# Keys in three chunks instead of four, grouped maxima products, and two output tiles begun during attention, in a two-layer decoder step

**Profile.** The page is one execution under the profiler, slowest core; times in us unless marked ns, Lnnn a source line. Parts: engine busy times, 40 slices in busy tenths (PEclk is TensorE's granted clock), DMA queues, the critical chain, the costliest instruction groups (busy, mean ns, idle before and its releaser), DMA issues.

```text
span 537.3 us, 10590 instructions; the slowest of 8 cores (532.0 to 537.3 us)
## 1 busy us (share of the span) xinstructions
PE 513.9 (96%) x4349; PEld 495.7 (92%) x4349; DVE 270.5 (50%) x577; ACT 198.5 (37%) x457; POOL 105.4 (20%) x162
## 2 busy tenths in 40 slices
PE   3989999999998999999999999999999999999993
PEld 3979999999965769999999999999999999999993
DVE  0046889433864662699988856757616000000004
ACT  0035321214507672578888756520034000001002
POOL 4005888307350003600000002100030000000210
PEclk9999999999999998999999999999999999999997
DMA  8699020101281073677777766699896898885971
GB/s 245 229 302 324 8 83 15 69 0 32 74 272 71 1 237 109 228 258 270 246 274 264 247 226 243 226 307 305 274 298 230 292 304 276 297 273 206 155 245 43
DMA packets 17921, 108.23 MB, mean 201 GB/s; under 512 B 2700, under 2 KB 4092, under 8 KB 5712
## 3 DMA queue, kind: packets, MB, share of 16 engines
q1 hardware_dynamic: 16560, 104.45, 59.0%
q0 software_dynamic: 1312, 3.09, 2.0%
HBM read 106.04 MB, written 1.50 MB: 200 GB/s over the span
## 4 chain that ended last, share of the span: by engine, by line
PE 91%; DMA 4%; DVE 3%; ACT 1%; issue 1%; SPq 0%; ACTq 0%; DVEq 0%
PE PS L693 39%; PE PS L709 16%; PE PS L710 7%; PE PS L722 6%; PE PS L723 6%; PE PS L724 6%; DMA RINGW<-in_w_stream 2%; PE PS L890 2%; DMA XOWN<-in_x_own 2%; PE PS L902 2%; PE PS L800 1%; PE PS L875 1%; PE PS L801 1%; DVE Z L1554 1%; PE PS L830 1%
## 5 line engine op out<-in xcount | busy, mean ns | idle before, releaser
L1255 DVE TENSOR_TENSOR RINGL<-RINGW,WHI 128x1024 fp32r<-128x1024 f32 x61 | 73.7, 1222 | 16.2 <-ACT WHI L1152 16.2
L709 PE MATMUL PS<-X,WHI 128*128 128x302 f32 x320 | 80.8, 342 | 0.1
L710 PE MATMUL PS<-X,RINGL 128*128 128x152 f32 x320 | 75.0, 234 | 0.0
L693 PE MATMUL PS<-XA,RINGW 128*128 128x136 f32 x640 | 74.4, 278 | 0.0
L693 PEld LDWEIGHTS PS<-XA,RINGW 128*128 128x128 f32 x640 | 74.3, 189 | 0.0
L1152 ACT CAST WHI<-RINGW 128x1024 fp32r<-128x1024 f32 x62 | 63.8, 1045 | 0.0
L710 PEld LDWEIGHTS PS<-X,RINGL 128*128 128x128 f32 x320 | 61.3, 192 | 0.0
L709 PEld LDWEIGHTS PS<-X,WHI 128*128 128x128 f32 x320 | 60.3, 188 | 0.3 <-DVE X L1537 0.3
L709 PE MATMUL PS<-H,WHI 128*128 128x302 f32 x176 | 44.3, 342 | 0.0
L693 PE MATMUL PS<-XOWN,RINGW 128*128 128x181 f32 (+1 forms) x192 | 33.7, 343 | 10.6 <-DMA RINGW<-in_w_stream 10.1
L693 PEld LDWEIGHTS PS<-XOWN,RINGW 128*128 128x128 f32 x192 | 32.8, 216 | 11.3 <-DMA RINGW<-in_w_stream 7.6
(11 more groups left out here) (283 smaller groups left out, 1027.4 us busy)
## 6 DMA issues: line engine op xcount, KB each, us to landing
RINGW<-in_w_stream SPq DMA_DIRECT2D x88, 1024.0 KB, 5.8
XCARAW<-in_x_keys SPq DMA_DIRECT2D x2, 1064.0 KB, 9.0
XCBRAW<-in_x_keys SPq DMA_DIRECT2D x2, 1064.0 KB, 6.9
WKRAW<-in_w_k SPq DMA_DIRECT2D x2, 1024.0 KB, 16.7
WVRAW<-in_w_v SPq DMA_DIRECT2D x1, 1040.0 KB, 10.9
WVRAW<-in_w_v SPq DMA_DIRECT2D x2, 520.0 KB, 13.7
RINGW<-in_w_stream SPq DMA_DIRECT2D x2, 512.0 KB, 8.1
CST<-in_consts SPq DMA_DIRECT2D x1, 872.5 KB, 9.8
```

The lines of the kernel that those rows point to most:

```text
L693: m = pe.matmul(PS[:, bank(g), 0:n], weight(i), x(k), start=k == 0, stop=k == GROUPS[g][1] - 1)
L709: pe.matmul(PS[:, bank(g), 0:2 * n], WHI[:, no % HRING, i % HTL, :], x[:, k, 0:2 * n], start=k == 0, stop=False)
L710: m = pe.matmul(PS[:, bank(g), 0:n + n % 2], low_place(i // PT_)[:, i % PT_, :], x[:, k, 0:n + n % 2], start=False, stop=k == last)
L1255: return dve.tensor_tensor(out, raw, hi.bitcast(F32), ALU.subtract)
```

**Old kernel.**

| | before |
|---|---|
| time, 3 runs | 538.87, 559.38, 614.72 us (median 559.38) |
| profiled execution | 539.15 us, span 537.3 us on core 1 |
| spans of the cores | 532.0 to 537.3 us |
| granted TensorE clock, mean | 0.987 to 0.996 |
| TensorE busy | 513.9 us, 96% of the span |
| VectorE, ScalarE, GpSimd busy | 50%, 37%, 20% |
| chain that ended last | PE 91%, DMA 4%, DVE 3%, ACT 1% |
| key products, 266 columns | 384; 84 to 85 products of keys or values in 10 us |
| load of a chunk, 1,064 KB (3 of the 4) | second into its buffer: issued at 91.4 us, rounded from 97.7 to 99.7, split until 102.1 |
| L1406 VectorE maximum, 128x1040 | 1.24 us each |
| first 16 output products end, next 16 end | 206.10 us, 208.31 and 210.38 us by VectorE's reads |

**Task.**

```python
# layer 0 (even); layer 1 is a gated convolution and pooling, then SwiGLU again
a, q, k, v, lf = even_projections(xp, w_in_even[i], b_forget[i])   # h = x @ w_in, cut into u, g, q, k, v, f
conv_out = conformer_tail(a_ext, w_dw_a[i], b_dw_a[i], ln_a_g[i], ln_a_b[i])
att = fox_prompt(q, k, v, lf)      # 8 heads of 64, 1040 keys
mix_p = jnp.concatenate([conv_out, att.reshape(b, -1, ATT_B_CH)], axis=-1) @ w_out_even[i]
# the samples do the same, with 512 keys and values each from a paged cache
xp = layer_norm(DEEPNORM_ALPHA * xp + mix_p, ln_mix_g[layer], ln_mix_b[layer])
xp = layer_norm(DEEPNORM_ALPHA * xp + swiglu(xp, w_ffn_gate[layer], w_ffn_up[layer], w_ffn_down[layer]), ...)

def fox_attend(q, c_q, pos_q, k, v, c_k, pos_k):
    s = jnp.einsum('bqhd,bkhd->bhqk', q, k) * (HEAD_DIM_B ** -0.5)
    bias = c_q[..., None] - c_k[..., None, :]        # c: running sums of the log forget gates
    p = jax.nn.softmax(jnp.where(mask, s + bias, -jnp.inf), axis=-1)
    return jnp.einsum('bhqk,bkhd->bqhd', p, v)
```

**Modification.** The keys come in three chunks: blocks 0 and 1 with the whole tail (296 columns), then two of three blocks (384 columns). Values 0 to 2 run ahead of the first keys, and the other six between the first and the second keys. The gathers of cached keys are issued among the values. In a maxima round all score products come first, then all bias products, then the mask. The wait ahead of the first round needs one copied key tile less. Key sums move from rounds 1 to 8 to rounds 1 to 7. Four of eight products of output tile 0 are placed ahead of the last batch's value products, and four of tile 1 behind them.

```diff
-NCK = NSLOT // 2
-TW = TAIL // NCK
-KCW = 2 * P + TW
+CHUNK_SLOTS = ((0, 1, NSLOT - 1), (2, 3, 4), (5, 6, 7))
+NCK = len(CHUNK_SLOTS)
+TILES = tuple(s for slots in CHUNK_SLOTS for s in slots)
+KCW = 3 * P
+FIRST_W = 2 * P + TAIL
...
+            gp.wait_ge(idx_ready, 1)
+            for g in range(NPAGE):
+                gp.wait_ge(v_done, 2 * (NPAGE + g))
+                gp.indirect_dma_start(KTP[:, g, :], None, t["cache_k"], bass.IndirectOffsetOnAxis(ap=GIDX[:, g:g + 1], axis=0)).then_inc(kp_in, 16)
...
                 gp.indirect_dma_start(LFP[:, g, :], None, t["cache_f"], bass.IndirectOffsetOnAxis(ap=GIDX[0:NH, NPAGE + g:NPAGE + g + 1], axis=0)).then_inc(lp_in, 16)
             for g in range(NPAGE):
-                gp.wait_ge(k_done, HT * (NCK - 1) + g)
-                gp.indirect_dma_start(KTP[:, g, :], None, t["cache_k"], bass.IndirectOffsetOnAxis(ap=GIDX[:, g:g + 1], axis=0)).then_inc(kp_in, 16)
-            for g in range(NPAGE):
+                gp.wait_ge(k_done, HT * (NCK - 2) + g + 1)
                 gp.indirect_dma_start(VP[:, g, :], None, t["cache_v"], bass.IndirectOffsetOnAxis(ap=GIDX[:, g:g + 1], axis=0)).then_inc(vp_in, 16)
...
+            def out0_part(o, ks):
+
+                g = G_OUT0 + o
+                for k in ks:
+                    i = FIRST[g] + k
+                    if k == 0 or i % PT_ == 0:
+                        pe.wait_ge(w_in[slot(i // PT_)], 16 * loads(i // PT_))
+                    m = pe.matmul(PS[:, bank(g), 0:N0], weight(i), MIX0[:, k, :], start=k == 0, stop=k == KT - 1)
+                    if k == KT - 1:
+                        m.then_inc(acc_done, 1)
...
             def conv_stats():
@@ -774,15 +781,13 @@
             pe.wait_ge(pads_zero, 1)
             value_tile(0, value_weights)
             value_tile(1)
+            value_tile(2)
             pe.wait_ge(wk_lo, 2)
             pe.wait_ge(taken, G_Q + HT)
             keys(0)
-            value_tile(2)
-            value_tile(3)
+            for v in range(3, NSLOT):
+                value_tile(v)
             keys(1)
-            for v in range(4, NSLOT):
-                value_tile(v)
-            keys(2)
 
             pe.wait_ge(v_taken, 2 * NSLOT)
             pe.wait_ge(lf_ready, 1)
@@ -790,25 +795,24 @@
                 m = pe.transpose(PS[0:NH, 4 + s // 4, s % 4 * P:(s % 4 + 1) * P], LF[:, s * NH:(s + 1) * NH], IDN)
             m.then_inc(lft_done, 1)
             conv_stats()
-            keys(3)
+            keys(2)
...
             def own_scores(u):
                 base = (0, 3)[u % 2]
                 pe.wait_ge(kr_ready, u // 2 + 1)
                 for b, lo, hi in key_parts(NKEY):
-                    out = PS[:, base + b, 0:hi - lo]
-                    pe.matmul(out, QZR[:, u, :], KR[:, u // 2, lo:hi], start=True, stop=False)
-                    m = pe.matmul(out, NSELB[:, u, :], CB[:, lo:hi], start=False, stop=b > 0)
-                    if b == 0:
-                        m = pe.matmul(PS[:, base, 0:P], IDB[:], MQB[:], start=False, stop=True)
-                m.then_inc(mx_done, 1)
+                    pe.matmul(PS[:, base + b, 0:hi - lo], QZR[:, u, :], KR[:, u // 2, lo:hi], start=True, stop=False)
+                for b, lo, hi in key_parts(NKEY):
+                    pe.matmul(PS[:, base + b, 0:hi - lo], NSELB[:, u, :], CB[:, lo:hi], start=False, stop=b > 0)
+                pe.matmul(PS[:, base, 0:P], IDB[:], MQB[:], start=False, stop=True).then_inc(mx_done, 1)
 
             def halo_scores(u):
                 base, rows = (0, 3)[u % 2], NH * HP
                 for b, lo, hi in key_parts(NKEY):
+                    for c in range(HT):
+                        pe.matmul(PS[0:rows, base + b, 0:hi - lo], QBH[:, c, :], KR[:, c, lo:hi], start=c == 0, stop=False)
+                for b, lo, hi in key_parts(NKEY):
                     out = PS[0:rows, base + b, 0:hi - lo]
-                    for c in range(HT):
-                        pe.matmul(out, QBH[:, c, :], KR[:, c, lo:hi], start=c == 0, stop=False)
                     m = pe.matmul(out, NBDB[:], CB[:, lo:hi], start=False, stop=b == 1)
                     if b == 0:
                         m = pe.matmul(PS[0:rows, base, 0:2 * P], IDB[:, 0:rows], MHB[:, 0:2 * P], start=False, stop=True)
@@ -826,8 +830,8 @@
             def key_sums(u):
...
                 pe.wait_ge(c_ready, 1)
-                for s in (u - 1,) if u < NH else (u - 1, u):
-                    m = pe.matmul(PS[:, 6, s * NH:(s + 1) * NH], LFT[:, s * P:(s + 1) * P], const("nsel", NH), start=True, stop=True)
+                for s in (u,) if u < NH - 1 else (u, u + 1):
+                    m = pe.transpose(PS[:, 6, s * NH:(s + 1) * NH], LFT[:, s * P:(s + 1) * P], IDN[0:NH, 0:NH])
                 m.then_inc(ckt_done, 1)
...
                     if b == 0:
                         maxima_turned()
-                    else:
+                    m = pe.matmul(out, const("nbds"), CSP[:, lo:hi], start=False, stop=b == 0)
+                    if b:
                         m = pe.matmul(out, IDN, const("ms"), start=False, stop=True)
                 m.then_inc(mx_done, 1)
...
-            pe.wait_ge(k_taken, HT * NCK)
+            pe.wait_ge(k_taken, HT * NCK - 1)
             for u in range(NH + 1):
                 if u == 1:
+                    pe.wait_ge(k_taken, HT * NCK)
 
                     pe.wait_ge(lft_taken, 3)
                 if u >= 2:
                     pe.wait_ge(mx_ready, u - 1)
                 (own_scores if u < NH else halo_scores)(u)
-                if u:
+                if u < NH:
                     key_sums(u)
...
-            for b in range(HT * per_pair + 1):
-                if b < HT * per_pair:
+            last = HT * per_pair
+            for b in range(last + 1):
+                if b < last:
                     biases(b)
                     scores(b)
                 if b == 2:
@@ -948,6 +953,13 @@
                     values(b - 1)
                 if b % per_pair == 1 and b > 1:
                     totals(b // per_pair - 1)
+                if b == last - 1:
+
+                    pe.wait_ge(conv_mixed, HT)
+                    pe.wait_ge(taken, G_Q + HT)
+                    pe.wait_ge(exp_done, BATCH * b)
+                    out0_part(0, range(HT))
+            out0_part(1, range(HT))
...
+            pe.wait_ge(att_ready, HT - 1)
+            pe.wait_ge(satt_ready, 1)
+            for o in range(2):
+                out0_part(o, range(HT, KT - 1))
+            pe.wait_ge(att_ready, HT)
+            for o in range(2):
+                out0_part(o, (KT - 1,))
+            summed(0, lambda k: MIX0[:, k, :])
...
-            act.wait_ge(ckt_done, NH)
-            act.copy(CKT[:, 0:(NSLOT - 1) * NH], PS[:, 6, 0:(NSLOT - 1) * NH]).then_inc(ckt_ready, 1)
...
+            act.activation(STAT[:, 2, 184:185], ONE[:, 0:1], ACT.Exp)
+            act.wait_ge(ckt_done, NH)
...
-                if n == 1:
+                if n == 2 * BATCH - 1:
...
-                if v in (2, 4):
-                    chunk_low(v // 2 + 1)
-
-                for _ in range(24 if v in (1, 3) else 6 if v < NSLOT - 1 else 0):
+                if v == 4:
+                    chunk_low(2)
+
+                for _ in range((6, 3, 30, 10, 3, 10, 10, 10, 0)[v]):
...
-                if s == 2 * BATCH and p:
+                if s == 2 * BATCH - 1 and p:
                     attended(p - 1)
```

More of the change, by code:

```diff
@@ L224, in build @@
         mixer_at = o
+        CB, _ = at("CB", o, [P, NKP], BF16)
         AEXT, o = at("AEXT", o, [P, HT, AE])
@@ L237, in build @@
         KTR, o = at("KTR", o, [P, HT, NKP])
-        VA, o = at("VA", o, [P, NSLOT, HT, VAUG])
+        VA, o = at("VA", o, [P, NSLOT, HT, P])
+        KTP, o = at("KTP", o, [P, NPAGE, HT * PAGE])
         FZ, o = at("FZ", o, [P, NSLOT * NH])
@@ L262, in build @@
         WKH, WKL, WKRAW, x_at = split_pair("WK", wk_at, [P, KT, HALF])
-        XH0, XL0, XRAW0, o = split_pair("XCA", x_at, [P, KT, KCW])
-        LFP, o = at("LFP", o, [NH, NPAGE, PAGE])
+        XAH, XAL, XARAW, _ = split_pair("XCA", x_at, [P, KT * FIRST_W + TPAD])
+        XCH, XCL, XCRAW, o = split_pair("XCC", x_at, [P, KT * KCW])
         assert o <= 229344
-        XH1, XL1, XRAW1, o = split_pair("XCB", ring_at, [P, KT, KCW])
-        XTH, XTL, XTRAW, o = split_pair("XT", o, [P, KT * TAIL + TPAD])
+        XBH, XBL, XBRAW, o = split_pair("XCB", ring_at, [P, KT * KCW])
         assert o <= ring_at + RING * PT_ * P * 4
-        XH, XL, XRAW = (XH0, XH1), (XL0, XL1), (XRAW0, XRAW1)
+        XH, XL, XRAW = (XAH, XBH, XCH), (XAL, XBL, XCL), (XARAW, XBRAW, XCRAW)
         KR, o = at("KR", shared, [P, HT, SEQ + META], F32R)
@@ L279, in build @@
         RQ, o = at("RQ", o, [P, PQ], BF16)
+        VP, o = at("VP", o, [P, NPAGE, HALF])
+        LFP, o = at("LFP", o, [NH, NPAGE, PAGE])
         assert o <= wk_at
-        KTP, o = at("KTP", x_at, [P, NPAGE, HT * PAGE])
-        VP, o = at("VP", o, [P, NPAGE, HALF])
-        assert o <= x_at + 2 * KT * KCW * 4
```

(87 more changed lines are left out.)

26 lines of the change are left out of this document (2 added, 24 removed).

**After the run.** Run time went down by 1.2%.

| | before | after |
|---|---|---|
| time, median of 6 runs | 543.97 us (536.26 to 614.72) | 532.32 us (531.67 to 607.75) |
| profiled execution | 539.15 us | 531.89 us, span 530.1 us on core 2 |
| spans of the cores | 532.0 to 537.3 us | 526.7 to 530.1 us |
| ratio of the times | | 0.9884, 95% interval 0.9852 to 0.9916 |

The medians, here and in the experiments, hold a few runs in which cores ran at a much lower clock; the ratios are taken without those. The ratio says 1.16%, or 6.2 us of 538. The forecast was 8.9 us.

A forecast was written before the change was run, and what follows sets the result against it. TensorE was taken to bound the stretch. The terms 0.7 + 0.85 + 1.9 + 0.9 + 1 + 3 + 0.5 summed to 8.9 us off 539, likeliest 530 us, range 526 to 535.

The forecast's parts named there:

- Keys in fewer, wider products, 0.7 us: Key stage: 96 of 384 product starts go at 8 ns each, while the columns streamed stay 1,064; 0.7 us.
- First maxima product 0.85 us earlier: Start of the maxima: the last ScalarE copy is needed only for the second head, so the 0.85 us delay goes.
- Grouping takes 1.9 us off the heads, VectorE then sets the pace: Eight heads of the maxima, 12.44 us: with products grouped, VectorE's reduction and hand-over set 1.32 us a head; 1.9 us gained.
- Key sums and ScalarE's copy out of the halo round, 0.9 us: Halo round: key sums leave it (0.55 us) and ScalarE's 0.4 us copy behind them is hidden; 0.9 us.
- Maxima turned before the sample's bias products, 1 us: Sample's stretch: bias products (1.06 us) then run under VectorE's 1.34 us chain; 1 us counted, allowing for the last reduction.
- End of attention, 3 + 0.5 us: Fourteen output products fill waits and an earlier reciprocal ends sums sooner, 3 of about 3.9 us; fewer small waits, 0.5 us.
- The larger third chunk arrives in time: Key loads: 1.5 MB must land, be rounded and split within 17 us; about 16 us by size, so it just fits.
- The strongest way to the other side, late loads and gathers: Third chunk lands late, gathers among the values hold GpSimd's convolution work; TensorE waits 12 us together, clock falls: 542 us.

**Why the prediction was wrong in its size.**

The forecast was a gain of 8.9 us, and 6.2 us (1.16%) were measured; the direction and the range (526 to 535 us, measured 532.3) held. The main cause of the gain is that TensorE, busy in 96% of the span, lost work and waits in the maxima and at the end of attention: per core, in the mean, 1.7 us in the eight heads (1.43 without a disturbance that three cores had before), 1.1 in the halo round, 2.2 in attention with the first output tiles. With all of that put back and only the three chunks kept, the kernel took 538.3 us, a ratio of 0.9995 to the kernel before. The shortfall has two parts of like size. The terms that the forecast added up to 8.9 us measured 6.8 us (1.2, 0.9, 1.4, 1.1, 0 and 2.2, below). And two new waits of TensorE took 0.9 and 0.8 us back in the mean of the cores, up to 2.8 and 1.9 on one; the forecast had put nothing in its sum for them. What is left to 6.2 us is the disturbance of before (0.3) and the start of the program up to the first value product (0.8), which differs by more than that between kernels that are equal there (39.6 and 41.7 us).

- **Keys in fewer, wider products, 0.7 us.** The mechanism held and the sum came out a little higher. The 119 ns a product were read from 84 in 10 us; by their starts it is 124. The gain was 1.2 us, of which 0.9 in the products themselves (four chunks 47.4 us, three 46.5). Product starts lie 124 ns apart at 266 columns, 136 at 296 and 174 to 177 at 384, so a start costs 13 to 17 ns beyond the columns at 2.4 GHz, and the wide ones cost more. The Trainium skill (TensorE: Matmul & The Clock Gate, section "Wait — 56ns, not 53.3ns?") gives, from start to start, the columns at 2.4 GHz plus about 2.5 ns for back-to-back products. The trace does not agree for these products of fp32 data: 384 columns would be 162.5 ns by it.
- **First maxima product 0.85 us earlier.** Right: from the last keys to the first maxima product it takes 0.92 us less than with the chunks alone (16.79 against 17.71 us).
- **Grouping takes 1.9 us off the heads, VectorE then sets the pace.** The step that failed is the reason. The forecast had the grouped products take so little that VectorE's maximum, 1.32 us a head, would be what is waited for. The heads gained 1.43 us (12.38 to 10.95 on undisturbed cores). TensorE, which nowhere waits there, still sets the pace at 1.37 us a round. Grouping is a minor part: with the order of before alone put back they took 11.50 us, so it is worth 0.55. The larger part is that a key sum is now a transpose, which passes TensorE as one instruction in 0.15 us, where the product was two in 0.31: nine of them save 1.4 us, and that more than pays for the two sums, 0.6 us before, that moved in from the halo round. The forecast had not priced this line of the diff at all. With the product back, still grouped and with all nine sums, the heads took 12.36 us, so that their total came as near to the forecast as it did is luck. The Trainium skill (TensorE: Matmul & The Clock Gate, section "Terms") says that this chip's transpose mode is four times faster for fp32; the trace shows a factor of two for these small ones, 0.15 against 0.31 us.
- **Key sums and ScalarE's copy out of the halo round, 0.9 us.** Right: 1.09 us.
- **Maxima turned before the sample's bias products, 1 us.** Wrong, it gave nothing: the stretch took 3.84 us before and 3.86 after, and 3.84 with the old place put back. VectorE's chain of 1.34 us had already run under TensorE's other products except for 0.4 us, and turning early meets a new wait of 0.2 us for the last reduction.
- **End of attention, 3 + 0.5 us.** Mis-sized: 2.2 us in the mean. The forecast had sixteen output products take 3.9 us in the kernel before, and most of that in reach. That row was one tile of eight (the trace shows each as two instructions), and eight take 2.07 us at the full clock. Putting the tiles and the reciprocal back cost 1.4 us of TensorE's time and 2.0 us in the time (ratio 0.9922, with a 95% interval from 0.9884 to 0.9960, which overlaps that of the changed kernel). The clock is 0.6 us of the rest, in the mean. In the kernel before it fell on cores 1, 3 and 4, the three with the longest spans, for 1.66 us each, and in none of the 8 cores of the changed kernel. The forecast took that one core for all. Since the slowest core makes the time, the fall still counts there. That the tiles keep the clock up is not shown: with them put back the wait of 1.2 us was there again, and the clock fell on none of the 8 cores.
- **The larger third chunk arrives in time.** Right: TensorE did not wait for it; six value tiles took 34.5 us, 5.75 each.
- **The strongest way to the other side, late loads and gathers.** It was put at two waits of 12 us together, outside the sum. The right place, not the right way, and less of it. The third value tile runs ahead of the keys now and needs the bank of the first; ScalarE copied that bank behind the rounding of the key weights, which land late. On core 5 that was 2.8 us. With the copy moved ahead the wait was gone on all cores; that the time fell by it is not shown (ratio 0.9904, 0.9869 to 0.9938), and the core that ended last in the profiled execution, core 2, had not waited there. And in every trace that issues the gathers of cached values 1.3 us apart at the end of the second keys, the four cores of one die stop for 0.6 to 2.6 us. With the gathers spread over the last keys as well, no core stopped in the one execution profiled, and the kernel took 530.96 us, a ratio of 0.9846 (0.9770 to 0.9922), which does not part it from the changed kernel's 0.9884.

**What to carry to other kernels.**

Price every changed operation by its own row: a small key sum that became a transpose gave more than the reordering around it. A reordering of an engine that is never idle is worth only the waits and the change-over gaps that the rows show, so look for what already runs under a chain before calling it exposed. When a consumer is moved ahead of a stage, follow whose bank it needs and what the engine that frees it does first; and on several cores, count a loss as often as it appears on the cores that end last.

**What the runs showed of the hardware that was not expected.**

- With four indirect gathers of cached values issued 1.3 us apart, the third was followed by a stop of ScalarE, VectorE, GpSimd and TensorE on the four cores of one die (0 to 3 in one trace, 4 to 7 in five), which added 0.6 to 2.6 us between the gate transposes and the products of the squares; the fourth gather began late by it (on core 2 at 122.7, 124.0, 125.3 and 128.1 us). That was in six of six traces with the changed order of keys. The kernel before has, in the heads, 0.65 to 0.95 us more on cores 5 to 7, some 5 us after its own gathers, as close together, began. With the gathers 4.2 us and more apart, and later, there was none in the one trace.
- The granted clock at the end of attention fell on three of eight cores and not on the others, with the same instructions and the same waits of TensorE: 61.4 against 59.8 us in that stretch. In the five traces in which output products fill the last waits it fell on none of 40 cores. With the products put back behind the wait, and TensorE waiting 1.2 us, it fell on none of 8 either, so what decides it stays open.
- Products of fp32 data rounded for the fast path, 266, 296 and 384 columns wide, start 13 to 17 ns further apart than their columns take at 2.4 GHz; in the maxima a round is 0.07 us shorter when the products of one number type stand together.
